# Root-mean-square norms: Sqrt on ScalarE and RECIPROCAL on VectorE instead of Ln and Exp on ScalarE

## The chip, the cores and the metric

The kernel runs on one core of a Trainium2 chip. The metric is device time of one execution in microseconds; of several executions the median is given. A TensorE, a VectorE, a ScalarE, a GpSimd and a SyncE work side by side, each with its own queue, and wait for one another by semaphores.

## The reference

Two layers of a transformer-like backbone over 512 latent tokens and 256 context tokens, 1024 channels. What matters here is the norm, which stands in four places of each layer and, a head at a time, once more in the recurrence:

```python
def rms_norm(x, g):
    xf = x.astype(F32)
    y = xf * lax.rsqrt(jnp.mean(xf * xf, axis=-1, keepdims=True) + EPS)
    return (y * g.astype(F32)).astype(x.dtype)

for l in range(DEPTH):
    u = modulate(rms_norm(x, g_pre_mix[l]), sh1, sc1) @ w_in[l]
    ...                                  # four head groups: two attentions, Fourier, recurrence
    od, _, _ = hgrn2_bidir(...)
    o_d = hgrn_out(od, gd, hgrn_norm_g[l])          # rms_norm of each head, times silu(gd)
    mix = jnp.concatenate([merge(o_a), o_b, merge(o_c), o_d], axis=-1) @ w_out[l]
    x = x + gt1 * rms_norm(mix, g_post_mix[l])
    ffn = swiglu(modulate(rms_norm(x, g_pre_ffn[l]), sh2, sc2), w_ffn_in[l], w_ffn_out[l])
    x = x + gt2 * rms_norm(ffn, g_post_ffn[l])
```

Context tokens go through the same weights; in the last layer they are needed only up to the projections, so its later norms have 512 tokens instead of 768.

## The kernel before

Channels lie on the 128 partitions, tokens on the free axis: a tensor of 1024 channels is eight chunks of 128x768. Weights stream through a ring of three tiles of 128x1024; ScalarE splits off the high part of each (`split_hi`, L496), VectorE the low part (`split_lo`, L1008), and TensorE makes three passes for each product (L692). The order within each engine is written out by hand; each engine runs its own program over both layers.

A norm takes these steps. Squares come from ScalarE (`mean_square`, L533) or, behind a projection, from GpSimd and, for the last chunk, ScalarE (`late_mean_square`, L544). TensorE sums them over partitions with a matrix of ones into `ps[2]` (L722, L734), so that each partition holds the sum for each token. ScalarE turns the sum into the inverse root: Ln of mean plus epsilon (L539), then Exp with scale -0.5 (L540), into `rstd`. The two functions come from two function tables, and a table load stands ahead of each. VectorE's `pre_norm` (products at L1079, then `h_lo` at L1086) or `post_norm` (L1101, then the residual addition at L1105) multiplies by it; its small column work (L1059 to L1094) stands ahead of the wait for `rstd_ready`. TensorE's next projection waits for the first chunk of `pre_norm`. There are eight such norms: five of 768 columns (four of layer 0, the first of layer 1) and three of 512.

The recurrence `hgrn` ends with a norm per head, for two pairs of heads. ScalarE squares the outputs of each pair (L658), TensorE sums per head (L955), ScalarE runs Ln and Exp for pair 0 and then for pair 1 (L661, L662), and VectorE multiplies twice per pair (L1315, L1317). When the last product is done, the output projection's inputs are split (L667 on ScalarE, L1383 on VectorE) and TensorE goes on. Earlier in the recurrence ScalarE computes gates by Sigmoid (L634, L635) and stages keys (L628).

At the start of layer 0 VectorE still computes conditioning columns (L1345) when the first sum of squares is ready. Behind the first norm, ScalarE runs one small Exp for the gates' bounds (L601), for which VectorE waits.

Of the kernel before, what the change touches and what calls it, by code (L numbers as in the profile page):

```python
# [20 lines left out]
F32 = mybir.dt.float32  # L21
# [91 lines left out]
def hybrid_kernel(nc, xT, cvec, wstream, adaT, badaT, gT, rpb, wf, sink, lbT, hgT, dftL, dftC, dftD, rotm,  # L113
                  rope, swamask, namask, lvmask, sqc, out):
    with ExitStack() as ctx:
# [25 lines left out]
        hid_lo = at("hid_lo", [P, 8, TOK], F32R, r_big, 8 * CH)  # L141
        sq = at("sq", [P, 2, TOK], F32, r_big, 16 * CH)
        tmp = at("tmp", [P, 2, TOK], F32, r_big, 18 * CH)
        lnms = at("lnms", [P, TOK], F32, r_big, 20 * CH)
        rstd = at("rstd", [P, TOK], F32, r_big, 21 * CH)
        f_t = at("f_t", [P, NC, TOK], F32, r_f)
        raw = at("raw", [P, RING, D], F32, r_w)
# [21 lines left out]
        col_gs = small("col_gs", [P, NC, 2])  # L169
        col_gg = small("col_gg", [P, NC, 2])  # L170
        eps_c = small("eps_c", [P, 1])
        sinks = small("sinks", [P, DEPTH, 4])
        sink8 = small("sink8", [P, DEPTH, 4])
        lbc = small("lbc", [P, 2, DEPTH, 2])
# [40 lines left out]
        hatt = [at(f"hatt{p}", [P, 2, TOK], F32, r_h, 24576 + 6144 * p) for p in range(2)]  # L215
        hkt = [at(f"hkt{p}", [P, 2, TOK], F32, *a) for p, a in enumerate(((r_h, 36864), (r_big, (UB - 1) * CH)))]
        hd = [at(f"hd{p}", [P, 2, TOK // 2], F32, r_h, 43008 + 3072 * p) for p in range(2)]
        hms = at("hms", [P, TOK], F32, r_h, 43008)
        hs = [at(f"hs{p}", [P, TOK], F32, r_f, (6 + p) * CH) for p in range(2)]
        hq = [at(f"hq{p}", [P, 2, TOK], F32, r_big, 2 * p * CH) for p in range(2)]  # L220
        hv = [at(f"hv{p}", [P, 6, P], F32, r_big, (KS + p) * CH) for p in range(2)]
# [27 lines left out]
        ada_0_ld = [sem(f"ada_first_loaded{k}") for k in range(ADA_FIRST)]  # L249
        ada_0_done = sem("ada_first_done")  # L250
        sq_ready, sq_used = sem("squares_ready"), sem("squares_used")
        rstd_ready = sem("rstd_ready")
        scaled = sem("scaled_ready")
        hhi_ready, hlo_ready = sem("h_hi_ready"), sem("h_lo_ready")
        x_upd, pn_m = sem("x_updated"), sem("post_norm_scaled")
# [228 lines left out]
        def _(act):  # L484
# [11 lines left out]
                    act.activation(w_hi[:, k % RING].rearrange("p c n -> p (c n)"), raw[:, k % RING], ACT.Copy)\  # L496
                       .then_inc(w_hi_done, 1)

            def copy_phase(g0, n, dst, b0, T):

                for b in range(2 * n):
                    k = 2 * g0 + b
                    split_hi(k + 2)
                    act.wait_ge(blk_done, k + 1)
                    act.activation(as_product(dst[:, b0 + b, 0:T], T), product_of(ps[b % 2], T), ACT.Copy)\  # L505
                       .then_inc(bank_free[b % 2], 1)

            def splits_only(g0, n):

                for b in range(2 * n):  # L510
                    split_hi(2 * g0 + b + 2)

            def ffn_in(g0, n, T):
                for i in range(n):
# [21 lines left out]

            def inverse_root(T):
                act.wait_ge(sq_used, nsq[0])
                link(act.activation(lnms[:, 0:T], ps[2][:, 0:T], ACT.Ln, bias=eps_c[:, 0:1], scale=1.0 / D))  # L539
                act.activation(rstd[:, 0:T], lnms[:, 0:T], ACT.Exp, scale=-0.5).then_inc(rstd_ready, 1)  # L540

            def late_mean_square(T):

                act.activation(lnms[:, 0:T], f_t[:, NC - 1, 0:T], ACT.Square).then_inc(sq_ready, 1)  # L544
                nsq[0] += 1
                inverse_root(T)

# [45 lines left out]
            for l in range(DEPTH):  # L593
                tp, T = TP[l], width[l]
                if l == 0:
                    act.wait_ge(s_in, 16 * 6)
                    act.wait_ge(consts_done, 1)
                    pre_norm(TOK, lambda c: act.wait_ge(x_ld[2 * c // NC], 16))

                    act.wait_ge(consts_done, 2)  # L600
                    act.activation(lbt[:], lbt[:], ACT.Exp).then_inc(consts_done, 1)  # L601
                    copy_phase(tp["proj"], N_PROJ // 2, u_t, 0, TOK)
                else:
                    pre_norm(TOK, lambda c: act.wait_ge(x_upd, 2 * l * NC - NC + c + 1))
                    copy_phase(tp["proj"], N_PROJ_CTX // 2, u_t, 0, TOK)
                    copy_phase(tp["proj"] + N_PROJ_CTX // 2, (N_PROJ - N_PROJ_CTX) // 2, u_t, N_PROJ_CTX, LAT)
# [24 lines left out]
                for p in range(2):  # L631
                    for d in range(2):
                        fz = u_t[:, (FF, FB)[d] + p, :]
                        link(act.activation(hk[p][:, d], fz, ACT.Sigmoid, scale=-1.0))  # L634
                        ins = act.activation(fz, fz, ACT.Sigmoid)  # L635
                    ins.then_inc(hg_gate, 1)
                    if l == 0:
                        stage_keys(0, p)
                for i in range(0 if l else 1, LEVELS):
                    for p in range(2):  # L640
                        stage_keys(i, p)
# [16 lines left out]
                    act.activation(hkt[p][:, 0, 0:T], ps[2 * p][:, 0:T], ACT.Square).then_inc(hg_sq[p], 1)  # L658
                for p in range(2):
                    act.wait_ge(hg_ms[p], l + 1)  # L660
                    link(act.activation(hms[:, 0:T], ps[2 * p + 1][:, 0:T], ACT.Ln, bias=eps_c[:, 0:1], scale=1.0 / HD))  # L661
                    link(act.activation(hkt[p][:, 1, 0:T], hms[:, 0:T], ACT.Exp, scale=-0.5))  # L662
                    act.sem_inc(hg_rs[p], 1)

                act.wait_ge(mix_done, MIXERS * l + 4)
                for c in range(NC):
                    act.activation(h_hi[:, c, 0:T], f_t[:, c, 0:T], ACT.Copy).then_inc(hhi_ready, 1)  # L667
                copy_phase(tp["wout"], N_OUT // 2, f_t, 0, T)
                act.wait_ge(bank_free[0], tp["wout"] + N_OUT // 2 + 1)
                act.wait_ge(bank_free[1], tp["wout"] + N_OUT // 2 + 1)  # L670
                late_mean_square(T)
# [1 line left out]
                for p, kc in enumerate(FFN_CHUNKS):  # L673
                    ffn_in(tp["in", p], kc, T)
                    if p == 0:
                        copy_phase(tp["out", p], N_OUT // 2, f_t, 0, T)
                    else:
                        splits_only(tp["out", p], N_OUT // 2)
                act.wait_ge(bank_free[0], tp["end"] + 1)
                act.wait_ge(bank_free[1], tp["end"] + 1)  # L680
                late_mean_square(T)
# [3 lines left out]
        def _(pe):  # L685
# [42 lines left out]
            def late_mean_square(T):  # L728

                late[0] += 1  # L730
                for j, (ready, count, src) in enumerate(((sq_sum, late[0], sq[:, 1]), (sq_ready, nsq[0] + 1, lnms))):
                    pe.wait_ge(ready, count)
                    for lo, hi, _ in STREAMS[:2 if T == TOK else 1]:
                        mm = pe.matmul(ps[2][:, lo:hi], ones, src[:, lo:hi], start=j == 0, stop=j == 1)  # L734
                mm.then_inc(sq_used, 1)
                nsq[0] += 1
# [259 lines left out]
        def _(dve):  # L996
# [69 lines left out]
            def pre_norm(l, sh, sc, g, T):  # L1066

                cols(l, sh, col_sh)
                cols(l, sc, col_sc)
                link(dve.scalar_tensor_tensor(col_gs[:], col_sc[:], 1.0, gain(l, g), ALU.add, ALU.mult))  # L1070
                nrs[0] += 1
                dve.wait_ge(rstd_ready, nrs[0])
                st = STREAMS[:2 if T == TOK else 1]
                for c in range(NC + 1):
                    if c >= 2:
                        dve.wait_ge(hlo_ready, nlo[0])
                    if c < NC:
                        for lo, hi, v in st:
                            dve.scalar_tensor_tensor(tmp[:, c % 2, lo:hi], x[:, c, lo:hi], col_gs[:, c, v:v + 1],  # L1079
                                                     rstd[:, lo:hi], ALU.mult, ALU.mult).then_inc(scaled, 1)  # L1080
                    if c:
                        for lo, hi, v in st:
                            nhi[0] += 1
                            nlo[0] += 1
                            dve.wait_ge(hhi_ready, nhi[0])
                            dve.scalar_tensor_tensor(h_lo[:, c - 1, lo:hi], tmp[:, (c - 1) % 2, lo:hi],  # L1086
                                                     col_sh[:, c - 1, v:v + 1], h_hi[:, c - 1, lo:hi].bitcast(F32),
                                                     ALU.add, ALU.subtract).then_inc(hlo_ready, 1)
                dve.wait_ge(hlo_ready, nlo[0])

            def post_norm(l, gt, g, T):

                cols(l, gt, col_gg)
                link(dve.tensor_tensor(col_gg[:], col_gg[:], gain(l, g), ALU.mult))  # L1094
                nrs[0] += 1
                dve.wait_ge(rstd_ready, nrs[0])
                st = STREAMS[:2 if T == TOK else 1]
                for c in range(NC + 1):
                    if c < NC:
                        for lo, hi, v in st:  # L1100
                            dve.scalar_tensor_tensor(f_t[:, c, lo:hi], f_t[:, c, lo:hi], col_gg[:, c, v:v + 1],  # L1101
                                                     rstd[:, lo:hi], ALU.mult, ALU.mult).then_inc(pn_m, 1)
                    if c:
                        dve.wait_ge(pn_m, nm[0] + c * len(st))
                        dve.tensor_tensor(x[:, c - 1, 0:T], x[:, c - 1, 0:T], f_t[:, c - 1, 0:T], ALU.add)\  # L1105
                           .then_inc(x_upd, 1)
                nm[0] += NC * len(st)
                nx[0] += NC
                dve.wait_ge(x_upd, nx[0])
# [112 lines left out]
            def hgrn(l):  # L1222
# [89 lines left out]
                        dve.sem_inc(hg_st[p], 1)  # L1312
                for p in range(2):
                    dve.wait_ge(hg_rs[p], l + 1)
                    link(dve.scalar_tensor_tensor(hatt[p][:, 0, 0:T], ps[2 * p][:, 0:T], hgain[:, l, p:p + 1],  # L1315
                                                  hkt[p][:, 1, 0:T], ALU.mult, ALU.mult))
                    link(dve.tensor_tensor(f_t[:, 6 + p, 0:T], hatt[p][:, 0, 0:T], u_t[:, GD + p, 0:T], ALU.mult))  # L1317
# [177 lines left out]
```

## Time and profile before

| | us |
|---|---|
| median of 3 runs | 1978.0 |
| lowest and highest run | 1976.04, 1981.36 |
| profiled execution | 1975.02 |
| its span | 1973.2 |
| TensorE matmuls busy | 1730.3 |
| VectorE busy | 984.6 |
| ScalarE busy | 623.0 |

The profiled execution is one execution; the rows below are from it. Starts are counted from the beginning of its span. PE is TensorE, DVE VectorE, ACT ScalarE.

### The profile page before, as it was taken

What the parts mean: (1) busy time and instruction counts of PE and PEld (TensorE: products, weight loads), DVE (VectorE), ACT (ScalarE), POOL (GpSimd) and SP (SyncE); (2) the same over time, 40 slices, a digit from 0 to 9 for tenths busy, and PEclk for the clock granted to TensorE, in tenths of its full rate; (3) what the DMA queues carried; (4) which work ended last, traced back from release to release, by engine and by line L of the source; (5) the groups of instructions that cost most, each with busy time, mean ns of one, the idle gap of its engine ahead of it and who ended that gap; (6) DMA issues with size and microseconds to landing.
All of it is one profiled execution on the core that took longest, in us unless ns stands there. A gap on an engine that the chain in (4) does not pass through costs nothing.

```text
span 1973.2 us, 24651 instructions
## 1 busy us (share of the span) xinstructions
PE 1730.3 (88%) x10460; PEld 1525.4 (77%) x10460; DVE 984.6 (50%) x1606; ACT 623.0 (32%) x817; POOL 146.6 (7%) x184
## 2 busy tenths in 40 slices
PE   2799987857969999999999969998847899999996
PEld 1799955656959999999999959975535577887874
DVE  7844447782775554554622371116693343133334
ACT  3322235743252222221122152234543443232231
POOL 1000000000500000000000400001000300000003
PEclk9899998868989999999999989999858999999998
DMA  8443331001313333442422212242100223332332
GB/s 314 136 128 128 128 59 48 2 2 43 129 38 125 126 128 128 128 128 96 129 65 64 75 72 75 75 103 40 40 1 22 64 75 96 96 97 85 97 96 96
DMA packets 80238, 176.61 MB, mean 90 GB/s; under 512 B 38896, under 2 KB 39408, under 8 KB 79872
## 3 DMA queue, kind: packets, MB, share of 16 engines
q1 hardware_dynamic: 67008, 123.62, 20.5%
q0 software_dynamic: 13120, 51.41, 7.5%
q8 instruction: 83, 1.36, 0.3%
q14 instruction: 27, 0.22, 0.0%
HBM read 172.91 MB, written 2.10 MB: 89 GB/s over the span
## 4 chain that ended last, share of the span: by engine, by line
PE 78%; DVE 14%; ACT 4%; issue 2%; DMA 2%; DVEq 0%; ACTq 0%; SPq 0%
PE psum L692 69%; PE psum L798 2%; PE psum L754 2%; DVE s_sb L1147 1%; PE psum L809 1%; DMA ada_0a<-in_adaT 1%; DVE f_t L1101 1%; PE psum L832 1%; DVE hk L1269 1%; DVE x L1105 1%; DVE hd L1283 1%; DVE tmp L1079 1%; PE psum L722 1%; DVE psum L1345 1%; PE psum L949 1%
## 5 line engine op out<-in xcount | busy, mean ns | idle before, releaser
L692 PE MATMUL psum<-h_hi,w_hi 128*128 128x384 f32 (+1 forms) x1872 | 549.5, 353 | 56.5 <-DVE h_lo L1086 31.4
L692 PE MATMUL psum<-h_lo,w_hi 128*128 128x384 f32 (+1 forms) x1872 | 547.1, 352 | 0.0
L692 PE MATMUL psum<-h_hi,w_lo 128*128 128x384 f32 (+1 forms) x1872 | 546.4, 351 | 0.0
L1008 DVE TENSOR_TENSOR w_lo<-raw,w_hi 128x1024 fp32r<-128x1024 f32 x194 | 240.6, 1241 | 465.0 <-ACT w_hi L496 464.7
L692 PEld LDWEIGHTS psum<-h_hi,w_hi 128*128 128x128 f32 x1872 | 345.3, 190 | 81.0 <-issue 57.3
L496 ACT ACTIVATE w_hi<-raw 128x1024 fp32r<-128x1024 f32 x194 | 205.7, 1060 | 566.9 <-DMA raw<-in_wstream 566.9
L692 PEld LDWEIGHTS psum<-h_lo,w_hi 128*128 128x128 f32 x1872 | 346.3, 190 | 19.3
L692 PEld LDWEIGHTS psum<-h_hi,w_lo 128*128 128x128 f32 x1872 | 345.2, 190 | 19.9
L1019 DVE CUSTOM_DVE_ANT_0 psum<-ada_w,c_b 128x1024 f32<-128x1024 f32 x160 | 206.4, 1290 | 8.5 <-DVE ada_t L1019 0.2
L1047 DVE TENSOR_TENSOR tmp<-tmp,psum 128x768 f32<-128x768 f32 (+1 forms) x44 | 36.1, 821 | 279.9 <-PE psum L692 279.9
L692 PE MATMUL psum<-hid_hi,w_hi 128*128 128x384 f32 (+1 forms) x528 | 161.0, 359 | 15.4 <-DVE w_lo L1008 13.3
L692 PE MATMUL psum<-hid_lo,w_hi 128*128 128x384 f32 (+1 forms) x528 | 159.6, 356 | 0.0
L692 PE MATMUL psum<-hid_hi,w_lo 128*128 128x384 f32 (+1 forms) x528 | 159.5, 356 | 0.0
L692 PEld LDWEIGHTS psum<-hid_hi,w_hi 128*128 128x128 f32 x528 | 97.4, 190 | 26.9 <-DVE w_lo L1008 17.1
L692 PEld LDWEIGHTS psum<-hid_lo,w_hi 128*128 128x128 f32 x528 | 98.2, 191 | 6.8
L692 PEld LDWEIGHTS psum<-hid_hi,w_lo 128*128 128x128 f32 x528 | 97.9, 190 | 7.2
L722 PE MATMUL psum<-sq,consts 128*128 128x512 f32 (+1 forms) x112 | 48.6, 586 | 56.9 <-ACT sq L533 56.9
L407 POOL DMA_DIRECT2D ada_w<-in_adaT x78 | 41.5, 532 | 757.6 <-DVE ada_t L1019 585.8
L421 POOL TENSOR_TENSOR sq<-f_t 128x768 f32<-128x768 f32 (+1 forms) x28 | 39.5, 1410 | 725.6 <-DVE f_t L1034 519.4
L722 PEld LDWEIGHTS psum<-sq,consts 128*128 128x128 f32 x112 | 22.8, 219 | 82.3 <-issue 49.1
L505 ACT ACTIVATE u_t<-psum 128x768 f32<-128x768 f32 (+1 forms) x44 | 33.6, 764 | 125.4 <-PE psum L692 125.4
L523 ACT ACTIVATE hid_hi<-tmp 128x768 fp32r<-128x768 f32 (+1 forms) x44 | 32.5, 739 | 122.2 <-DVE tmp L1047 122.2
(168 smaller groups left out, 1525.4 us busy)
## 6 DMA issues: line engine op xcount, KB each, us to landing
raw<-in_wstream SPq DMA_DIRECT2D x196, 512.0 KB, 3.5
ada_w<-in_adaT POOLq DMA_DIRECT2D x80, 512.0 KB, 4.2
ada_0a<-in_adaT SPq DMA_DIRECT2D x6, 1024.0 KB, 14.4
fn_l<-in_dftL POOLq DMA_DIRECT2D x2, 2048.0 KB, 8.1
na_r<-in_rpb SPq DMA_DIRECT2D x64, 64.0 KB, 3.2
x<-in_xT POOLq DMA_DIRECT2D x2, 1536.0 KB, 14.2
ada_0b<-in_adaT SPq DMA_DIRECT2D x2, 1024.0 KB, 19.1
out_xT<-x SPq DMA_DIRECT2D x4, 512.0 KB, 2.8
```

The source lines that it names most:

```text
L407: pool.dma_start(ada_w[:, u], adaT[2 * q + (2 * ADA_FIRST + u)]).then_inc(ada_ld[u], 16)
L421: link(pool.tensor_tensor(sq[:, 1 if b == 0 else 0, 0:T], f, f, ALU.mult))
L496: act.activation(w_hi[:, k % RING].rearrange("p c n -> p (c n)"), raw[:, k % RING], ACT.Copy)\
L505: act.activation(as_product(dst[:, b0 + b, 0:T], T), product_of(ps[b % 2], T), ACT.Copy)\
L523: act.activation(hid_hi[:, i, 0:T], tmp[:, 1, 0:T], ACT.Copy).then_inc(hid_hi_done, 1)
L692: mm = pe.matmul(ps[u][:, at:at + hi - lo], w[:, slot, k], r[:, k, lo:hi], start=first, stop=last)
L722: mm = pe.matmul(ps[2][:, lo:hi], ones, sq[:, c % 2, lo:hi], start=c == 0, stop=c == NC - 1)
L754: mm = pe.matmul(ps[b][:, lo:hi], fn_ab[:, lo // P + j, 256 * b + P * part:256 * b + P * part + P], tab[:, j, part], start=j + part == 0, ...
L798: mm = pe.matmul(dst, q, keys, start=True, stop=True)
L1008: dve.tensor_tensor(w_lo[:, k % RING].rearrange("p c n -> p (c n)"), raw[:, k % RING], w_hi[:, k % RING].rearrange("p c n -> p (c n)").bit ...
L1019: dve.tensor_tensor_reduce(ps[3][:], ada_w[:, u], c_b[:, v], 1.0, 0.0, ALU.mult, ALU.add, ada_t[:, u, v:v + 1]).then_inc(ada_done, 1)
L1047: dve.tensor_tensor(as_product(tmp[:, 1, 0:T], T), as_product(tmp[:, 0, 0:T], T), product_of(ps[1], T), ALU.mult).then_inc(bank_free[1], 1)
```

## The change

Ln and Exp give way to one Sqrt on ScalarE, into `rms` (per pair `hms[p]` in the recurrence), and a reciprocal on VectorE, which now waits for `rms_ready` and makes `rstd` (or the pair's factor) itself ahead of its first product. A one-column Sqrt, `fetch_root_table`, stands at four kinds of places: ahead of the first norm, behind the gates of each recurrence, ahead of the last product copy of each output projection, and behind the last weight split of each layer.

```diff
+            def fetch_root_table():
+                act.activation(root_of[:], eps_c[:], ACT.Sqrt)
...
-            def copy_phase(g0, n, dst, b0, T):
+            def copy_phase(g0, n, dst, b0, T, root_next=False):
                 for b in range(2 * n):
                     k = 2 * g0 + b
                     split_hi(k + 2)
+                    if root_next and b == 2 * n - 1:
+                        fetch_root_table()
                     act.wait_ge(blk_done, k + 1)
...
-            def splits_only(g0, n):
+            def splits_only(g0, n, root_next):
                 for b in range(2 * n):
                     split_hi(2 * g0 + b + 2)
+                if root_next:
+                    fetch_root_table()
...
             def inverse_root(T):
                 act.wait_ge(sq_used, nsq[0])
-                link(act.activation(lnms[:, 0:T], ps[2][:, 0:T], ACT.Ln, bias=eps_c[:, 0:1], scale=1.0 / D))
-                act.activation(rstd[:, 0:T], lnms[:, 0:T], ACT.Exp, scale=-0.5).then_inc(rstd_ready, 1)
+                act.activation(rms[:, 0:T], ps[2][:, 0:T], ACT.Sqrt, bias=eps_c[:, 0:1], scale=1.0 / D).then_inc(rms_ready, 1)
...
                     act.wait_ge(consts_done, 1)
+                    fetch_root_table()
                     pre_norm(TOK, lambda c: act.wait_ge(x_ld[2 * c // NC], 16))
...
                     if l == 0:
                         stage_keys(0, p)
+                fetch_root_table()
                 for i in range(0 if l else 1, LEVELS):
...
                     act.wait_ge(hg_ms[p], l + 1)
-                    link(act.activation(hms[:, 0:T], ps[2 * p + 1][:, 0:T], ACT.Ln, bias=eps_c[:, 0:1], scale=1.0 / HD))
-                    link(act.activation(hkt[p][:, 1, 0:T], hms[:, 0:T], ACT.Exp, scale=-0.5))
-                    act.sem_inc(hg_rs[p], 1)
+                    act.activation(hms[p][:, 0:T], ps[2 * p + 1][:, 0:T], ACT.Sqrt, bias=eps_c[:, 0:1], scale=1.0 / HD)\
+                       .then_inc(hg_rs[p], 1)
...
-                copy_phase(tp["wout"], N_OUT // 2, f_t, 0, T)
+                copy_phase(tp["wout"], N_OUT // 2, f_t, 0, T, True)
...
-                        splits_only(tp["out", p], N_OUT // 2)
+                        splits_only(tp["out", p], N_OUT // 2, p == len(FFN_CHUNKS) - 1)
...
                 nrs[0] += 1
-                dve.wait_ge(rstd_ready, nrs[0])
+                dve.wait_ge(rms_ready, nrs[0])
+                link(dve.reciprocal(rstd[:, 0:T], rms[:, 0:T]))
...
                     dve.wait_ge(hg_rs[p], l + 1)
+                    link(dve.reciprocal(hkt[p][:, 1, 0:T], hms[p][:, 0:T]))
                     link(dve.scalar_tensor_tensor(hatt[p][:, 0, 0:T], ps[2 * p][:, 0:T], hgain[:, l, p:p + 1],
```

The wait and the reciprocal stand in both `pre_norm` and `post_norm` of VectorE. `rms` and the renamed `last_sq` share the place of the old `lnms`.

## Rows read from the trace of the kernel before

**Rows 1.** The page: the chain that ended last, shares of the span by engine.
```profile
PE 78%; DVE 14%; ACT 4%; issue 2%; DMA 2%; DVEq 0%; ACTq 0%; SPq 0%
```

**Rows 2.** Groups by line: busy us, mean ns of one, idle us before.
```profile
L540 ACT ACT_TABLE_LOAD x8 | 10.3, 1283 | 0.1
```

**Rows 3.** Waits, longest in total first: us in total, times, longest.
```profile
DVE hatt L1315 <- ACTq L663: 33.9, 4, 15.6
...
DVE f_t L1101 <- ACT rstd L540: 16.3, 4, 5.4
```

**Rows 4.** Timelines of ScalarE and VectorE, first norm of layer 0: start us, us.
```profile
49.15 0.84 ACT L540 ACTIVATE rstd<-lnms 128x768 f32<-128x768 f32 x1
...
56.39 2.21 DVE L1079 SCALAR_TENSOR_TENSOR tmp<-x,col_gs,rstd 128x512 f32<-128x512 f32 x4
```

**Rows 5.** The same timelines, norm behind the output projection of layer 0.
```profile
542.96 0.90 ACT L539 ACTIVATE lnms<-psum,eps_c 128x768 f32<-128x768 f32 x1 [0.35 <-PE psum L734]
...
544.33 0.17 DVE L1094 TENSOR_TENSOR col_gg<-col_gg,gcol 128x16 f32<-128x16 f32 x1
546.11 2.21 DVE L1101 SCALAR_TENSOR_TENSOR f_t<-f_t,col_gg,rstd 128x512 f32<-128x512 f32 x4 [1.61 <-ACT rstd L540]
```

**Rows 6.** The same timelines, norm ahead of the FFN of layer 0.
```profile
564.56 0.90 ACT L539 ACTIVATE lnms<-psum,eps_c 128x768 f32<-128x768 f32 x1 [0.77 <-PE psum L722]
...
567.72 2.21 DVE L1079 SCALAR_TENSOR_TENSOR tmp<-x,col_gs,rstd 128x512 f32<-128x512 f32 x4 [5.47 <-ACT rstd L540]
```

**Rows 7.** Timelines of TensorE, ScalarE and VectorE, last norm of layer 1.
```profile
1955.86 1.12 PE L734 MATMUL psum<-lnms,consts 128*128 128x512 f32 x2 [0.64 <-ACT lnms L544]
...
1957.12 0.69 ACT L539 ACTIVATE lnms<-psum,eps_c 128x512 f32<-128x512 f32 x1
...
1959.86 1.41 DVE L1101 SCALAR_TENSOR_TENSOR f_t<-f_t,col_gg,rstd 128x512 f32<-128x512 f32 x2 [4.47 <-ACT rstd L540]
```

**Rows 8.** Timelines of TensorE and VectorE, head norms of layer 0.
```profile
456.30 2.85 PE L955 MATMUL psum<-hkt,consts 128*128 128x512 f32 x8
...
461.68 1.02 DVE L1315 SCALAR_TENSOR_TENSOR hatt<-psum,hgain,hkt 128x768 f32<-128x768 f32 x1 [15.56 <-ACTq L663]
462.73 0.96 DVE L1317 TENSOR_TENSOR f_t<-hatt,u_t 128x768 f32<-128x768 f32 x1
...
467.26 0.96 DVE L1317 TENSOR_TENSOR f_t<-hatt,u_t 128x768 f32<-128x768 f32 x1
```

**Rows 9.** The same timelines, head norms of layer 1.
```profile
1499.72 1.98 PE L955 MATMUL psum<-hkt,consts 128*128 128x512 f32 x4
...
1508.55 0.75 DVE L1315 SCALAR_TENSOR_TENSOR hatt<-psum,hgain,hkt 128x512 f32<-128x512 f32 x1 [2.62 <-ACTq L663]
1509.34 0.69 DVE L1317 TENSOR_TENSOR f_t<-hatt,u_t 128x512 f32<-128x512 f32 x1
```

**Rows 10.** Groups of VectorE by line: one linked, one behind idleness, all 40, two neighbours.
```profile
L1330 DVE RECIPROCAL lb<-lb 128x4 f32<-128x4 f32 x1 | 0.2, 178 | 0.0
...
L1160 DVE RECIPROCAL rinv<-sums 128x2 f32<-128x2 f32 x1 | 0.2, 166 | 0.5 <-ACT s_sb L579 0.5
...
L1160 DVE RECIPROCAL rinv<-sums 128x2 f32<-128x2 f32 x40 | 6.4, 159 | 4.3 <-ACT s_sb L579 4.3
...
L1331 DVE TENSOR_TENSOR lb<-lbt,lb 128x4 f32<-128x4 f32 x1 | 0.2, 164 | 0.0
...
L1059 DVE TENSOR_TENSOR col_sh<-ada_c,bada 128x16 f32<-128x16 f32 x1 | 0.2, 176 | 0.0
```

**Rows 11.** Stretches of TensorE: from:to, length, busy (count), granted clock, DMA share, GB/s.
```profile
571.10:591.10 20.00, 19.97 (x106) 0.92 0.08 28
1165.60:1185.60 20.00, 19.95 (x99) 0.85 0.04 12
```

**Rows 12.** Timeline of ScalarE: idle us ahead, in brackets, with what ended it.
```profile
399.59 0.94 ACT L628 ACTIVATE hs<-hk 128x768 f32<-128x768 f32 x1 [9.06 <-DVE hk L1269]
...
80.56 0.21 ACT L601 ACTIVATE lbt<-lbt 128x8 f32<-128x8 f32 x1 [7.74 <-DVE lbt L1326]
```

## What the change should do, predicted from the trace of before

> **What bounds the kernel now.** I read three views in this order. The chain of waits comes first: TensorE holds 78% of the time that sets the end, VectorE 14% and ScalarE 4% [rows 1]. So the end is set by long runs of matmuls with small serial stretches between them, and the norms lie in those stretches. The waits come second: VectorE stood still 16.3 us in four places for the root of a norm, and 33.9 us in four places ahead of the first product of the head norms [rows 3]. The timelines of both engines round each norm come third, because only they show which part of a norm's work lies on the path and which is covered. What the reader is to see there: the table load ahead of Ln runs before the sum of squares is finished, for Ln still waits 0.35 and 0.77 us for TensorE behind it [rows 5, 6], so it is covered already; the load ahead of Exp (1.283 us [rows 2]) and Exp itself are not. TensorE stands idle in these stretches, and every microsecond there moves all later work.
>
> **The terms.** A norm of 768 columns now costs, from the sum of squares on, Ln, load, Exp; the change leaves one Sqrt on ScalarE and puts a RECIPROCAL of the whole width and a wait for it into VectorE's queue. Sqrt reads the same bank with the same scale and bias as Ln, so I take Ln's time: 0.90 us at 768 columns [rows 5], 0.69 us at 512 [rows 7]. The handover from ScalarE to VectorE is 0.10 us and stays. The start after a linked instruction comes 0.03 us after its end (462.73 less 461.68, for an instruction of 1.02 us [rows 8]).
>
> The one unknown is the reciprocal. The trace has none wider than four columns. Two that started on an idle or waiting engine can be compared: 166 ns for 2 columns, 178 ns for 4 [rows 10], so 6.0 ns a column. A two-operand instruction beside them needs 164 ns for 4 columns, and one of 16 columns 176 ns [rows 10], 1.0 ns a column. So a column of the reciprocal costs several of VectorE's steps, and at full width that is all that counts. Bounds: against the neighbour of 4 columns, which has a step a column in it, (178 - 164) / 4 + 1.0 = 4.5, over a fixed 160 ns, so 3.6 us at 768 and 2.5 us at 512 columns; against the mean of 159 ns over 40 reciprocals of 2 columns [rows 10], which mostly follow another instruction closely, (178 - 159) / 2 = 9.5 ns, so 7.4 and 5.0 us. I take 6.0 ns, the pair with like starts: 0.154 us + 0.006 us a column, **R = 4.76 us at 768 columns, 3.23 us at 512**.
>
> The Trainium skill speaks against this change here: VectorE: DVE Perf Modes, in "First, the fixed hardware budget", says that the reciprocal runs iterative divide operations with a repeat count of 8. If that means eight steps a column, an estimate is 8.0 ns a column from the 1.0 ns step, 6.3 and 4.2 us, and the sum below would be about +40 us (2018 us). The rows show more than one step but only over 4 columns, so both stand.
>
> **The full norms, one by one** (R is added, the rest is what the old chain took):
> - First norm of layer 0: the old root was ready at 49.99, but VectorE came to it only at 56.39, right behind its own column work [rows 4]. Nothing is saved; the reciprocal starts there: R + 0.03 = +4.79.
> - Norm behind the output projection, layer 0: Sqrt would run 542.96 to 543.86, while VectorE is busy with column work to 544.50. The reciprocal starts at 544.53, and the first product at 544.56 + R against 546.11 before [rows 5]: R - 1.55 = +3.21.
> - Norm ahead of the FFN, layer 0: Sqrt 564.56 to 565.46, reciprocal from 565.56, product at 565.59 + R against 567.72 [rows 6]: R - 2.13 = +2.63. The norm at the end of layer 0 and the first of layer 1 have the same shape: three together, +7.89.
> - Norms of layer 1 at 512 columns, three alike: the last is shown. The squares end at 1956.98, Sqrt 1957.02 to 1957.71, reciprocal from 1957.81, product at 1957.84 + R against 1959.86 [rows 7]: R - 2.02 = +1.21, together +3.63.
>
> Sum of the eight: 4.79 + 3.21 + 7.89 + 3.63 = **+19.5 us**.
>
> **The head norms.** Both pairs' loads and functions run in a row on ScalarE now; VectorE's two products a pair fit between. The change does both Sqrt at once and puts both reciprocals on VectorE, where the second waits behind the first pair's products. Layer 0: half of the 2.85 us of square sums from 456.30 belong to pair 0, so Sqrt runs from 457.77 to 458.67, the reciprocal from 458.77. Then twice R + 0.03, the first product's 1.05 and the second's 0.96 (0.99 to the next start) end at 462.88 + 2 R = 472.40 against 468.22 [rows 8]: +4.18. Layer 1 the same way at 512 columns: Sqrt from 1500.70, reciprocal from 1501.49, end at 1504.54 + 2 R = 1511.00 against 1510.03 [rows 9]: +0.97. Sum **+5.15 us**. Behind this wait the eight copies and subtractions for the output projection, and TensorE.
>
> **The fetches, counted at nothing.** Each is a load of 1.283 us and a Sqrt of one column. The first lies ahead of squares whose root has 6.4 us to spare [rows 4]. The one in the recurrence lies where ScalarE stood idle for 9.06 us in layer 0 [rows 12]; in layer 1 it stands ahead of the first copies of keys. Those at the ends of the projections come while ScalarE waits for products. If cover is gone, each costs at most 1.5 us. The small Exp of layer 0 now needs its own load, in an idle stretch of 7.74 us [rows 12]: nothing if the load runs ahead of the wait, as loads do for Ln, else 1.28 us. SP's and GpSimd's queues are moved past nothing.
>
> **TensorE's clock.** The 20 us after TensorE's gap ahead of layer 0's FFN ran at a granted 0.92 of 2.4 GHz, those after the like gap ahead of layer 1's projections at 0.85 [rows 11]: some time at 1.2 GHz behind each. Longer gaps may turn the first into the second: 0.07 x 20 = 1.4 us, for perhaps two gaps. I count nothing and add 2.8 us to the upper end.
>
> Total: 19.5 + 5.15 = +24.7 us. On the profiled execution, 1975.0 us (span 1973.2 and 1.8 round it), that is 1999.7; this execution is 3.0 us under the median of the runs, 1978.0, and against that the time is **2002.7 us**.
>
> **The rivals.**
> - The reciprocal streams like any other VectorE instruction: 0.96 us at 768 and 0.69 us at 512 columns, the rows of a product of that width [rows 8, 9]. Seven wide and five narrow ones are 10.2 us against 24.8 us that the old chain gives back by the terms above: -14.6 us, 1963.4 us. It decides below 2.9 ns a column, where (24.8 - 12 x 0.154) / 7936 columns makes the sum nothing. For it: it needs just 12 ns of two short rows to be accident, and the reciprocals of 2 columns differ by 7 ns among themselves [rows 10]. Against it: the 166 ns came in like starts, and the row of 178 stands 14 ns over its neighbours. The Trainium skill, Vector Engine (DVE) Microarchitecture Reference, section "3.2 Anatomy of a single slice", says the divide chain spans all eight slices; were it pipelined through them, this rival would hold.
> - The root's table is not there when Sqrt comes (another function displaces it, so that the change doesn't do what it says). Then a load stands ahead of each Sqrt, as ahead of Ln today, and is covered as today: 0.1 us in three norms, 0.8 and 1.0 us in the head norms, in all about +27 us, 2005 us. So the early fetch itself is worth about 2 us.
> - The cost a column lies between 2.1 and 3.6 ns: then gains and losses meet, 1972 to 1984 us.
>
> **How the numbers follow.** Forecast 0.80, its own range 1991 us (4.5 ns) to 2033 us (9.5 ns and the clock). Streaming reciprocal 0.13, table missing 0.03, meeting point 0.04. The range for 8 in 10 is the forecast's with the missing table inside it: 1990 to 2032. About 0.3% (6 us) is what a measurement of this kernel can tell from no change. Slower 0.83, same 0.04, faster 0.13.
>
> **What would show it.** RECIPROCAL rows of 128x768 and 128x512 with means near 4.8 and 3.2 us; 12 of them, some 49 us of VectorE. The eight loads ahead of Exp [rows 2] gone, and none between the sum of squares and Sqrt. The wait of the first product on its root replaced by a reciprocal right ahead of it. TensorE's gap ahead of layer 0's FFN 2.6 us longer. If those rows read under 1 us, the sign is wrong, and the reason is the slope taken from two short rows.

## The result, and the profile after

The changed kernel takes 2002.97 us (median of 5 runs, 2001.95 to 2006.10) against 1977.68 us of the kernel before in the same batch: a ratio of 1.0137, 95% interval 1.0125 to 1.0148 (the two medians alone have 1.0128, inside it). It is slower by 25.3 us on the medians; 24.7 us were forecast, and 2002.7 us as the time. The profiled execution took 2004.41 us, its span is 2002.5 us.

The page of the changed kernel, part 1 (busy us, share of the span, instructions) and the chain that ended last by engine (the answer to [rows 1]):

```profile
PE 1733.0 (87%) x10460; PEld 1527.7 (76%) x10460; DVE 1034.7 (52%) x1618; ACT 591.9 (30%) x794; POOL 146.8 (7%) x184
...
PE 77%; DVE 16%; DMA 2%; ACT 2%; issue 2%; DVEq 0%; SPq 0%; ACTq 0%
```

VectorE is busy for 50.1 us more than before (984.6 us), ScalarE for 31.1 us less (623.0 us). On the chain VectorE gained two points, 14% to 16%, and ScalarE lost two, 4% to 2%. The shares are rounded to a point, some 20 us: they show that work left ScalarE's part of the chain and came on VectorE's, but not by how much more. Busy time alone would not have told this, for VectorE idles for half of the span; the chain tells that the added work lies on the path.

Groups by line of the changed kernel (line, engine, operation, out<-in, shapes, count | busy us, mean ns of one | idle us before, and what ended it); the loads answer [rows 2]:

```profile
L1083 DVE RECIPROCAL rstd<-rms 128x768 f32<-128x768 f32 x3 | 14.9, 4952 | 6.7 <-ACT rms L549 6.6
L1327 DVE RECIPROCAL hkt<-hms 128x768 f32<-128x768 f32 x2 | 9.9, 4952 | 12.7 <-ACT hms L672 12.7
L1108 DVE RECIPROCAL rstd<-rms 128x768 f32<-128x768 f32 x2 | 9.9, 4952 | 3.3 <-ACT rms L549 3.3
L1327 DVE RECIPROCAL hkt<-hms 128x512 f32<-128x512 f32 x2 | 6.7, 3353 | 9.2 <-ACT hms L672 9.1
L1108 DVE RECIPROCAL rstd<-rms 128x512 f32<-128x512 f32 x2 | 6.7, 3352 | 5.2 <-ACT rms L549 5.2
L503 ACT ACT_TABLE_LOAD x5 | 6.4, 1283 | 0.1
L549 ACT ACTIVATE rms<-psum,eps_c 128x768 f32<-128x768 f32 x5 | 4.5, 900 | 9.1 <-PE psum L732 5.8 <-PE psum L744 3.3
L1083 DVE RECIPROCAL rstd<-rms 128x512 f32<-128x512 f32 x1 | 3.4, 3352 | 3.3 <-ACT rms L549 3.3
```

The twelve reciprocals add up to 51.5 us. Each took 4.95 us at 768 columns and 3.35 us at 512. The root itself is what it was taken for: 900 ns, the time of Ln. No load stands on L549 any more; five loads stand on the fetch (L503), with 0.1 us of idle time ahead of them.

How this lies on the path is seen best at the norm ahead of layer 0's FFN. VectorE's and TensorE's timelines of the changed kernel (start us, us, [idle before <- what ended it]), against [rows 6]:

```profile
580.75 4.95 DVE L1083 RECIPROCAL rstd<-rms 128x768 f32<-128x768 f32 x1 [3.32 <-ACT rms L549]
585.73 2.21 DVE L1090 SCALAR_TENSOR_TENSOR tmp<-x,col_gs,rstd 128x512 f32<-128x512 f32 x4
...
589.14 0.98 PE L702 MATMUL psum<-h_hi,w_hi 128*128 128x384 f32 x2 [9.44 <-DVE h_lo L1097]
```

The wait of 5.47 us for ScalarE became 3.32 us of wait and 4.95 us of reciprocal: VectorE's idle time got shorter and its path longer. TensorE's idle time ahead of its first product is 9.44 us, 2.83 us more than in the kernel before, whose row of TensorE's timeline is:

```profile
571.13 0.98 PE L692 MATMUL psum<-h_hi,w_hi 128*128 128x384 f32 x2 [6.61 <-DVE h_lo L1086]
```

### The profile page after: what moved, and what is told of

Same layout as the page of the kernel before. It is cut to its first block, busy times and chain, and to the rows that moved or that the text cites. A ratio compares the mean times of both kernels' runs of the same rounds, so it can differ in the third digit from the quotient of the medians.

```text
span 2002.5 us, 24636 instructions
## 1 busy us (share of the span) xinstructions
PE 1733.0 (87%) x10460; PEld 1527.7 (76%) x10460; DVE 1034.7 (52%) x1618; ACT 591.9 (30%) x794; POOL 146.8 (7%) x184
## 4 chain that ended last, share of the span: by engine, by line
PE 77%; DVE 16%; DMA 2%; ACT 2%; issue 2%; DVEq 0%; SPq 0%; ACTq 0%
PE psum L702 67%; PE psum L808 2%; PE psum L764 2%; PE psum L819 1%; DVE s_sb L1159 1%; DMA ada_0a<-in_adaT 1%; DVE f_t L1113 1%; PE psum L842 1%; DVE hk L1281 1%; DVE rstd L1083 1%; DVE x L1117 1%; DVE hd L1295 1%; DVE hkt L1327 1%; DVE rstd L1108 1%; PE psum L732 1%
## 5 line engine op out<-in xcount | busy, mean ns | idle before, releaser
L702 PEld LDWEIGHTS psum<-hid_hi,w_hi 128*128 128x128 f32 x528 | 97.8, 191 | 27.1 <-DVE w_lo L1018 17.9
L732 PEld LDWEIGHTS psum<-sq,consts 128*128 128x128 f32 x112 | 24.3, 230 | 92.3 <-issue 51.4
```

Source lines behind the costliest of these rows:

```text
L702: mm = pe.matmul(ps[u][:, at:at + hi - lo], w[:, slot, k], r[:, k, lo:hi], start=first, stop=last)
L732: mm = pe.matmul(ps[2][:, lo:hi], ones, sq[:, c % 2, lo:hi], start=c == 0, stop=c == NC - 1)
```

## The experiments

Each ratio is against runs of the kernel before on the same chip in the same batch. The forecast's theory is that the reciprocal's width sets the result, and all else is small. Against it stand a time that the new waits cost for themselves, a table that isn't there, and clock lost behind longer gaps.

**A one-step operation in the reciprocal's place.** All twelve, like this one:

```diff
-                link(dve.reciprocal(rstd[:, 0:T], rms[:, 0:T]))
+                link(dve.tensor_tensor(rstd[:, 0:T], rms[:, 0:T], rms[:, 0:T], ALU.is_ge))
```

> The changed kernel with each of the twelve reciprocals replaced by a comparison of the same width that yields ones, so the inversion is left out; table fetches, Sqrt and waits stay. Theory (the loss is the reciprocal's duration, 4.95 us at 768 and 3.35 us at 512 columns, all of it on the path): a comparison takes 0.96 and 0.69 us, so 7 x 3.99 + 5 x 2.66 = 41.2 us come back in full from 2003, about 1962 us, under the kernel before. Rival (the loss comes from the new handover to VectorE, or from TensorE's clock behind the gaps, and not from the duration): the time stays at 1978 us or above.

Measured: 1962.81 us against 1976.12, ratio 0.9941 [0.9926, 0.9956]. Its group by line, columns as above:

```profile
L1083 DVE TENSOR_TENSOR rstd<-rms 128x768 f32<-128x768 f32 x3 | 2.9, 957 | 6.7 <-ACT rms L549 6.6
```

and its timeline of VectorE ahead of layer 0's FFN:

```profile
565.17 0.96 DVE L1083 TENSOR_TENSOR rstd<-rms 128x768 f32<-128x768 f32 x1 [3.32 <-ACT rms L549]
566.16 2.21 DVE L1090 SCALAR_TENSOR_TENSOR tmp<-x,col_gs,rstd 128x512 f32<-128x512 f32 x4
```

The same waits (3.32 us here as in the changed kernel), the same fetches, the same roots, and the kernel is faster than before by some 12 us. So neither the order, nor the handover, nor the fetch makes the change slow: the sign hangs on the 4 us by which the reciprocal is longer than a one-step instruction. The first rival's -14.6 us lies at the end of this interval (-8.7 to -14.6 us): its sum is near to what an instruction of one step a column gives in this place, and only the reciprocal isn't one.

**Each reciprocal twice.** The line above in a loop of two, at all three places:

```diff
+                for _ in range(2):
+                    link(dve.reciprocal(rstd[:, 0:T], rms[:, 0:T]))
```

> The changed kernel with each of the twelve reciprocals run twice in a row. Theory (every one of them lies whole on the path): 7 x 4.98 + 5 x 3.38 = +51.8 us over the changed kernel, about 2055 us. Rival (part of it finds cover, or longer gaps of TensorE cost more by its clock): under 2045 or over 2062 us.

Measured: 2054.16 us, ratio 1.0408 [1.0394, 1.0423], against 1.0137 with one. The second ones add 2.7% of 1973.29 us, 53.5 us; their own duration is 7 x 4.95 + 5 x 3.35 = 51.4 us. The head norms of layer 0 (timeline of VectorE):

```profile
472.83 9.94 DVE L1330 RECIPROCAL hkt<-hms 128x768 f32<-128x768 f32 x2 [13.97 <-ACT hms L672]
482.80 1.02 DVE L1331 SCALAR_TENSOR_TENSOR hatt<-psum,hgain,hkt 128x768 f32<-128x768 f32 x1
```

The time lies between the rival's 2045 and 2062 us. So, within the some 4 us that the two intervals leave open, every microsecond of reciprocal is a microsecond of the kernel, and nothing runs beside it that takes it up.

**Its price by width.** Behind the last norm of the changed kernel:

```diff
+            for n in (64, 128, 256, 384, 512, 768):
+                link(dve.reciprocal(tmp[:, 0, 0:n], x[:, 0, 0:n]))
+            for n in (256, 512):
+                link(dve.reciprocal(tmp[:, 0, 0:n], ps[2][:, 0:n]))
+            for n in (256, 512):
+                link(dve.reciprocal(tmp[0:64, 0, 0:n], x[0:64, 0, 0:n]))
+            for n in (256, 768):
+                link(dve.tensor_scalar(tmp[:, 0, 0:n], x[:, 0, 0:n], 2.0, None, ALU.mult))
```

> The changed kernel with ten more reciprocals and two multiplications at its very end on VectorE, behind the last residual addition: 64, 128, 256, 384, 512 and 768 columns from SBUF, 256 and 512 from PSUM, 256 and 512 on 64 partitions. Theory (a fixed price and a constant price a column): 0.15 us + 6.25 ns a column, so 0.55, 0.95, 1.75, 2.55, 3.35, 4.95 us, the same from PSUM and on half the partitions. Rival (the price a column depends on source or partitions): those rows differ by more than 5%.

One execution of this kernel was taken (2023.31 us), for its rows alone. Groups by line of its last 26 us:

```profile
L1410 DVE RECIPROCAL tmp<-x 128x768 f32<-128x768 f32 x1 | 5.0, 4953 | 0.0
L1412 DVE RECIPROCAL tmp<-psum 128x512 f32<-128x512 f32 x1 | 3.4, 3357 | 0.0
L1410 DVE RECIPROCAL tmp<-x 128x512 f32<-128x512 f32 x1 | 3.4, 3354 | 0.0
L1414 DVE RECIPROCAL tmp<-x 64x512 f32<-64x512 f32 x1 | 3.3, 3345 | 0.0
L1410 DVE RECIPROCAL tmp<-x 128x384 f32<-128x384 f32 x1 | 2.6, 2553 | 0.0
L1410 DVE RECIPROCAL tmp<-x 128x256 f32<-128x256 f32 x1 | 1.8, 1753 | 0.0
...
L1410 DVE RECIPROCAL tmp<-x 128x64 f32<-128x64 f32 x1 | 0.6, 553 | 0.0
L1416 DVE TENSOR_SCALAR tmp<-x 128x768 f32<-128x768 f32 x1 | 0.6, 560 | 0.0
```

From 64 to 768 columns the slope is (4953 - 553) / 704 = 6.25 ns a column, over a fixed 153 ns, and the widths between lie on that line. It is the same from PSUM as from SBUF, and for 64 partitions as for 128, to within 0.5%, where the rival wanted more than 5%. A multiplication by a constant did the same 768 columns in 560 ns.

**The full norms alone, and the head norms alone.** The first puts Ln and Exp back into the head norms and takes the recurrence's fetch and the heads' reciprocal out; its core:

```diff
-                    act.activation(hms[p][:, 0:T], ps[2 * p + 1][:, 0:T], ACT.Sqrt, bias=eps_c[:, 0:1], scale=1.0 / HD)\
-                       .then_inc(hg_rs[p], 1)
+                    link(act.activation(hms[0][:, 0:T], ps[2 * p + 1][:, 0:T], ACT.Ln, bias=eps_c[:, 0:1], scale=1.0 / HD))
+                    link(act.activation(hkt[p][:, 1, 0:T], hms[0][:, 0:T], ACT.Exp, scale=-0.5))
```

The second puts them back into the eight full norms and takes out their reciprocals and the other three fetches; its core:

```diff
-                act.activation(rms[:, 0:T], ps[2][:, 0:T], ACT.Sqrt, bias=eps_c[:, 0:1], scale=1.0 / D).then_inc(rms_ready, 1)
+                link(act.activation(lnms[:, 0:T], ps[2][:, 0:T], ACT.Ln, bias=eps_c[:, 0:1], scale=1.0 / D))
+                act.activation(rstd[:, 0:T], lnms[:, 0:T], ACT.Exp, scale=-0.5).then_inc(rstd_ready, 1)
```

> The eight full norms as changed, the head norms as before with Ln and Exp. Theory (terms of the prediction with the measured reciprocal): 4.98 + 3.40 + 3 x 2.82 + 3 x 1.33 = +20.8 us over the kernel before, about 1998.5 us. Rival (most of the loss lies in the head norms, where two reciprocals stand in a row on VectorE): under 1990 us.

> The head norms as changed, the eight full norms as before with Ln and Exp. Theory: 2 x 4.95 - 5.34 = 4.6 in layer 0 and 2 x 3.35 - 5.49 = 1.2 in layer 1, so +5.8 us, about 1983.5 us; with the run of full norms alone it should add up to the whole change. Rival (head norms carry most): 1990 us or above.

Measured: the full norms alone 1993.84 us, ratio 1.0095 [1.0072, 1.0118], which is 18.8 us (14.2 to 23.3); the head norms alone 1982.39 us, ratio 1.0043 [1.0027, 1.0058], which is 8.5 us (5.3 to 11.5). The two parts together, 0.95% and 0.43%, make 1.38%; the whole change has 1.37%. The intervals are wider than this agreement, some 0.3% for the sum, but the traces agree place by place: TensorE's gap ahead of layer 0's output projection is 15.78 us with the head norms alone and in the whole change, that ahead of layer 0's FFN 9.44 us with the full norms alone and in the whole change. So they add up, and neither hides the other. The forecast's +19.5 us and +5.15 us are inside the first interval and just under the second.

**No early fetch.** The body of the fetch becomes `pass`, so that the table is loaded where Sqrt first needs it:

```diff
-                act.activation(root_of[:], eps_c[:], ACT.Sqrt)
+                pass
```

> The changed kernel without any early fetch of the root's table; loads fall where Sqrt needs them. Theory (the load ahead of a norm is covered by the sum of squares): +0.8 and +1.0 us in the head norms, 0.1 us in the last norm, nothing elsewhere: about 2 us over the changed kernel, 2005 us. Rival (each of the fetched loads would stand on the path whole): four loads of 1.28 us, +5 us, 2008 us.

Measured: 2006.38 us, ratio 1.0159 [1.014, 1.0177]; that of the changed kernel is 1.0137 [1.0125, 1.0148], and the two overlap. By time alone the fetch can't be told from nothing, but place by place it can. ScalarE at the head norms of layer 0, first without the fetch:

```profile
461.29 0.81 ACT L669 ACTIVATE hkt<-psum 128x768 f32<-128x768 f32 x1 [4.47 <-PE psum L959]
462.12 1.28 ACT L672 ACT_TABLE_LOAD   x1
463.41 1.69 ACT L672 ACTIVATE hms<-psum,eps_c 128x768 f32<-128x768 f32 x2
```

then in the changed kernel:

```profile
463.35 0.81 ACT L669 ACTIVATE hkt<-psum 128x768 f32<-128x768 f32 x1 [4.47 <-PE psum L959]
464.83 0.90 ACT L672 ACTIVATE hms<-psum,eps_c 128x768 f32<-128x768 f32 x1 [0.67 <-PE psum L965]
466.12 0.90 ACT L672 ACTIVATE hms<-psum,eps_c 128x768 f32<-128x768 f32 x1 [0.39 <-PE psum L965]
```

From the square to the first root it is 2.12 us without the fetch and 1.48 us with it: the load of 1.28 us hides in part behind the wait for TensorE, and 0.64 us of it shows. In layer 1 it is 0.86 us, in the last norm 0.09 us, elsewhere nothing. The fetch is worth 1.6 us at these places. The table was there each time Sqrt came, so the rival of the missing table is out.

**One table for Ln and Exp, on the kernel before.** Of the change only the four places of its fetch are kept (ahead of the first norm, in the recurrence, ahead of a projection's last block, behind the FFN's last splits). There the table set that holds both functions is loaded; Ln and Exp stay as they were, and there is no reciprocal. So the two functions need not come from two tables, as they do in the kernel before.

```diff
+            def fetch_log_exp_table():
+
+                act.preload_act_table_set("natural_log_exp_and_others")
+
...
+                    fetch_log_exp_table()
```

> The kernel before, with Ln and Exp kept on ScalarE, and one table that holds both fetched at the places where the change fetches the root's table; no reciprocal. Theory (on the path of the kernel before lie the load ahead of Exp, and in the head norms all four loads of a layer): -1.3 us in each of four norms of 768 columns behind the first, -1.4 us in each of three of 512, -4.5 and -4.9 us in the head norms, about -19 us: 1959 us. Rival (those loads are covered by other work, as the ones ahead of Ln are): within 5 us of the kernel before.

Measured: 1960.93 us (1959.29 to 1963.25, 5 runs) against 1973.29, ratio 0.9937 [0.9924, 0.9951]: faster than either kernel. ScalarE and VectorE at the norm ahead of layer 0's FFN, against [rows 6]:

```profile
562.38 0.90 ACT L547 ACTIVATE lnms<-psum,eps_c 128x768 f32<-128x768 f32 x1 [2.07 <-PE psum L732]
563.31 0.84 ACT L548 ACTIVATE rstd<-lnms 128x768 f32<-128x768 f32 x1
...
564.26 2.21 DVE L1089 SCALAR_TENSOR_TENSOR tmp<-x,col_gs,rstd 128x512 f32<-128x512 f32 x4 [4.20 <-ACT rstd L548]
```

Exp follows Ln by 0.03 us. From Ln to the first product it is 1.88 us, against 3.16 us before: 1.28 us less, the load ahead of Exp [rows 2] and nothing else. Place by place the gains add up to 17.9 us: 4.41 and 4.69 in the head norms, 0.96 to 1.38 in the seven full norms behind the first, nothing in the first. On the medians only 12.4 us show (9.7 to 15.0 by the ratio's interval), so the 19 us that were expected of the whole kernel are a miss, though the places have nearly all of them. The two profiled executions lie 14.2 us apart, and their traces have the other 3.7 us outside the norms, in stretches of matmuls, of which the last section shows the largest; why they were longer stays open.

The Trainium skill, ScalarE: Activation LUTs, has this in its "Rules for kernel authors": where both exp and ln are needed, use the joint set, one load in place of two. The trace agrees, with the 1.28 us above; the kernel before, which calls both functions in a row, had eight loads for its Exp all the same [rows 2].

## Why the prediction was right

Right in sign, size and mechanism. Step by step, in the places' order, the growth of each place is the offset between the two traces behind it less the offset ahead of it. For the norm ahead of layer 0's FFN: the first product starts at 585.73 in place of 567.72, 18.01 us later, Sqrt at 579.75 in place of Ln at 564.56, 15.19 us later; the place grew by 2.82 us. Some places are counted from another row than the root's: the first norm from the start of the span, the head norms from the square sums, the norms of 512 columns from the last square, and of these the one ahead of layer 1's FFN from the last residual addition.

| place | forecast, us | with R as measured | trace, us |
|---|---|---|---|
| first norm, layer 0 | +4.79 | +4.98 | +4.81 |
| head norms, layer 0 | +4.18 | +4.56 | +4.64 |
| behind the output projection, layer 0 | +3.21 | +3.40 | +4.22 |
| ahead of FFN, end of layer 0, first of layer 1 | +2.63 each | +2.82 each | +2.82, +2.83, +2.83 |
| head norms, layer 1 | +0.97 | +1.21 | +1.34 |
| three norms of 512 columns | +1.21 each | +1.33 each | +1.35, +2.06, +1.34 |
| sum | +24.7 | +26.6 | +28.2 |

- **The reciprocal, the one unknown.** Forecast 4.76 and 3.23 us, measured 4.95 and 3.35. The slope from two rows of 2 and 4 columns [rows 10] was 6.0 ns; it is 6.25 ns. The term was too small by 7 x 0.19 + 5 x 0.13 = 2.0 us. The fixed part, 0.154 us, was right to 1 ns. The choice between the bounds (4.5 and 9.5 ns) by like starts carried the whole forecast, and it held; the bounds were further off. That it came within 4% is partly luck: the slope hangs on 12 ns between two rows, and [rows 10] has reciprocals of 2 columns 7 ns apart.
- **The eight steps.** The rows of 64 to 768 columns, measured above, have 6.25 ns a column, against the 1.0 ns of a one-step instruction: six steps, not eight.
- The Trainium skill, VectorE: DVE Perf Modes, "First, the fixed hardware budget", names a repeat count of 8. Read as eight steps a column, it gave 2018 us; the measurement decides against this reading, and what the page's count is a count of no run here shows.
- **Behind the output projection.** Here a step failed, though it moved little. The forecast let VectorE's column work set the reciprocal's start, as [rows 5] had it, and gave R - 1.55. Without the fetch the trace reads:

```profile
552.35 0.90 ACT L549 ACTIVATE rms<-psum,eps_c 128x768 f32<-128x768 f32 x1 [1.65 <-PE psum L744]
...
552.72 0.17 DVE L1105 TENSOR_TENSOR col_gg<-col_gg,gcol 128x16 f32<-128x16 f32 x1
553.35 4.95 DVE L1108 RECIPROCAL rstd<-rms 128x768 f32<-128x768 f32 x1 [0.46 <-ACT rms L549]
```

and in the changed kernel:

```profile
553.93 0.90 ACT L549 ACTIVATE rms<-psum,eps_c 128x768 f32<-128x768 f32 x1 [1.65 <-PE psum L744]
...
556.10 0.17 DVE L1105 TENSOR_TENSOR col_gg<-col_gg,gcol 128x16 f32<-128x16 f32 x1
556.31 4.95 DVE L1108 RECIPROCAL rstd<-rms 128x768 f32<-128x768 f32 x1
```

  The column work ended 0.5 us behind the start of the root in the one, 2.3 us behind it in the other, and 1.5 us in the kernel before. Its place moves from execution to execution, so either engine can be the later one: the cost is 2.84 us (552.35 to 558.34, less 3.15 before) or 4.22 us. It isn't the fetch that moves it: the run by widths, the same program up to its last norm as the changed kernel, has 3.41 us here, just the term, and the full norms alone, with a fetch in this place, 2.84 us. One execution can't tell which of two nearly equal ends sets a start; what moves the column work stays open.
- **The norm ahead of layer 1's FFN** grew by 2.06 us in this execution, counted from the last residual addition, and by 1.08 us in those without the fetch and with the full norms alone, which has a fetch here. From the last square to the first product it grew by 1.35 us, the term; the 0.7 us above it lies ahead of that, in how the squares and their sums follow the residual, and why it comes and goes stays open.
- **The head norms.** Both reciprocals lie on the path in full, one behind the first pair's products, as worked out: +4.64 and +1.34 us, 0.08 and 0.13 us from the terms with the measured R. TensorE's rows of layer 0, the square sums and the first product behind the head norms, in the changed kernel:

```profile
463.23 2.85 PE L965 MATMUL psum<-hkt,consts 128*128 128x512 f32 x8
...
481.86 0.98 PE L702 MATMUL psum<-h_hi,w_hi 128*128 128x384 f32 x2 [15.78 <-DVE h_lo L1396]
```

  In the kernel before the square sums start at 456.30 [rows 8] and the product here:

```profile
470.29 0.98 PE L692 MATMUL psum<-h_hi,w_hi 128*128 128x384 f32 x2 [11.14 <-DVE h_lo L1383]
```

- **The fetches at nothing.** Right, as far as can be told: the places' growth is explained without them, and without them only the two places above were shorter, which are as short with the fetch in the run of the full norms alone. The small Exp of layer 0 got a load of its own, as foreseen, and it ran ahead of the wait: no idle time ahead of the load, 6.4 us between it and the Exp.
- **TensorE's clock.** The 2.8 us at the upper end stood for longer gaps that turn 0.92 into 0.85 in the 20 us behind them. Ahead of layer 0's FFN the clock did fall, from 0.93 to 0.87, but ahead of layer 1's projections, where the gap grew as much, it rose from 0.86 to 0.92, and equal gaps have both figures: see the last section. The gap's length gave this term no ground.
- **The sum.** The places have +28.2 us, some 1.6 us of which are the two moves above, and the profiled executions lie 29.4 us apart, 4.1 us more than the medians (25.3). The terms with the measured R, 26.6 us, are inside the interval of the ratio, 24.7 to 29.3 us. So forecast and medians agree to 0.6 us partly by luck: the reciprocal was 2.0 us under, and executions differ by as much.

## What to carry to other kernels

Before an instruction takes the place of another on a path where other engines wait, price it a column, not a call: a pair of short rows from like starts gave the price within 4%, in part by luck, and its length at full width, five times that of a one-step instruction, decided the sign. Busy time that leaves one engine is no gain if it comes back on another in the same gap; look at what the first product waits for, and for how long from the sum of squares on. Where two functions of ScalarE follow each other with a load between, ask first whether one table holds both: that took away the load that the change went round, and it costs VectorE nothing.

## What the runs showed of the hardware

- **The reciprocal's rate.** 153 ns and 6.25 ns a column from 64 to 768 columns, whatever the source and for 64 or 128 partitions: about nine times a multiplication by a constant at 768 columns (4953 and 560 ns).
- **The clock behind a gap.** The granted clock of the 20 us behind a gap did not follow the gap's length. TensorE in the changed kernel, the first matmul behind a long and behind a short gap (timeline), and the 20 us from each (stretches: from:to, length, busy and count of the five engines, granted clock as a share of 2.4 GHz, DMA share, GB/s):

```profile
64.61 0.66 PE L702 MATMUL psum<-h_hi,w_hi 128*128 128x384 f32 x1 [15.36 <-DVE h_lo L1097]
...
1609.11 0.76 PE L702 MATMUL psum<-h_hi,w_hi 128*128 128x512 f32 x1 [6.66 <-DVE h_lo L1097]
```

```profile
64.61:84.61 20.00, 18.84 (x96) 18.52 (x96) 19.51 (x35) 8.02 (x13) 0.53 (x1) 0.89 0.07 15
1609.11:1629.11 20.00, 19.90 (x74) 15.94 (x75) 13.11 (x18) 9.90 (x13) 0.00 (x0) 0.85 0.15 53
```

  0.89 behind 15.36 us, 0.85 behind 6.66 us, and 0.91 behind the longest, 15.78 us. Nor do equal gaps give equal clocks. The 20 us behind the gap ahead of layer 0's FFN, TensorE alone (columns as in [rows 11]): behind 6.61 us in the kernel before and in that with the head norms alone, behind 9.44 us in the changed kernel and in that without the fetch:

```profile
571.13:591.13 20.00, 20.00 (x106) 0.93 0.08 28
...
575.95:595.95 20.00, 20.00 (x99) 0.85 0.02 3
...
589.14:609.14 20.00, 20.00 (x100) 0.87 0.04 6
...
586.19:606.19 20.00, 20.00 (x105) 0.92 0.07 22
```

  Over seven gaps the clock lay between 0.86 and 0.93 in the kernel before, between 0.85 and 0.92 in the changed one, and between 0.85 and 0.92 in the one with each reciprocal twice, whose gaps are the longest. The means of the seven are 0.90, 0.89 and 0.88; the kernel with one table for Ln and Exp, whose gaps are the shortest, has 0.87. So no loss that follows the gaps' length shows between these kernels.
- **Long stretches of matmuls differ.** Layer 0's FFN, the same matmuls, in the kernel before and in the changed one (columns as in the first two stretches above):

```profile
571.13:775.26 204.13, 201.76 (x1153) 200.98 (x1153) 116.68 (x168) 52.20 (x60) 11.62 (x22) 0.99 0.36 116
```

```profile
589.14:796.02 206.88, 204.54 (x1152) 203.76 (x1153) 116.85 (x169) 52.19 (x60) 11.63 (x22) 0.98 0.35 115
```

  2.75 us lie between a granted clock of 0.99 and of 0.98. It isn't the change's: the run by widths, the same program as the changed kernel up to its last norm, has the shorter one (204.32 us), and the kernel with one table for Ln and Exp the longer (207.21 us, 0.98). In the nine traces it took 204.1 to 204.7 us five times and 206.3 to 207.2 us four times, and not by the gap ahead: 204.74 us behind 14.43 us with each reciprocal twice, 207.21 us behind 5.33 us with one table. What decides between the two stays open. This stretch alone has 3.1 of the 3.7 us that the one-table kernel's trace lost outside the norms; a single execution can't carry a difference of a few microseconds.
